# Four token tiles first, and the filter's magnitudes added on GpSimd

### Which function is being tuned?

```python
def ada_params(cond, w_mod, b_mod):
    mod = jax.nn.silu(cond) @ w_mod + b_mod
    shift, scale, gate = jnp.split(mod[:, None, :], 3, axis=-1)
...
hs = rmsnorm(xs, norm_g[i]) * (1.0 + sc_s) + sh_s      # the layer's input
...
    proj = h @ w_in
    u_a, g_a, cq, ckv, krope, g_b = jnp.split(proj, SPLIT_E, axis=-1)
    y_a = hyena(u_a, conv_w, conv_b, (f_w1, f_b1, f_w2, f_b2, f_w3), skip)
    cq = rmsnorm(cq, qg)
    ckv = rmsnorm(ckv, kvg)
...
def hyena_filters(L, w1, b1, w2, b2, w3):
    ...
    h = jnp.sin(z @ w1 + b1)
    h = jnp.sin(h @ w2 + b2)
    h = (h @ w3).reshape(L, 2, D_A)
    h = h * jnp.exp(-t * deltas)[:, None, :]                       # decay
    h = h / jnp.sum(jnp.abs(h), axis=(0, 1), keepdims=True)        # magnitudes
```

### Which lines change?

Loads: `w_lat` and four token tiles come ahead of `w_mod`, the other five tiles behind it. The modulation's columns are transposed block by block between the products. Only tiles 0 to 3 are normalised, transposed and split ahead of the first latents; the rest is placed between the latent products of tiles 0, 1 and 2. GpSimd's root takes two tiles at once.

```diff
+            sp.dma_start(w_lat_raw, T["w_lat"]).then_inc(wlat_in, 16)
+            for t in range(4):
+                x_first(t)
             for i in range(4):
                 sp.dma_start(wm[i], T["w_mod"][i]).then_inc(wm_in[i], 16)
-            sp.dma_start(w_lat_raw, T["w_lat"]).then_inc(wlat_in, 16)
-            for t in range(NT):
-                ...
+            for t in range(4, NT):
+                x_first(t)
...
+            for e in range(KT):
+                input_T(e)
+                if e >= 3:
+                    keep_busy(3, 3)
+            pe.wait_ge(wl_lo, 1)
+            latents(0, lambda n: input_T(8 + n - 12) if n >= 12 else None)
...
+            latents(1, lambda n: input_T(12 + n // 4) if n % 4 == 0 else None)
+            for t in range(2, NT):
+                latents(t, (lambda n: input_T(16 + n // 2) if n % 2 == 0 else None) if t == 2 else None)
+                lat_T(t - 2)
+            for t in (NT - 2, NT - 1):
+                lat_T(t)
...
(ScalarE; VectorE in the same order)
+            for e in range(KT):
+                layer_input(e)
+            for t in range(4, PROMPT):
+                first_square(t)
+            for e in range(KT, 2 * KT):
+                layer_input(e)
+                if e == KT + 1:
+                    latent_squares(0)
+            first_square(PROMPT)
+            for e in range(2 * KT, 3 * KT):
+                layer_input(e)
```

```diff
-        decay = [WR[:, 2048 + DA * t:2048 + DA * (t + 1)] for t in range(6)] + [VR[:, 4608:5120], SCR[:, 8832:8832 + DA], WX[:, 0:DA]]
+        decay = [VR[:, 4608:5120], SCR[:, 8832:8832 + DA]] + [WR[:, 2048 + DA * t:2048 + DA * (t + 1)] for t in range(6)] + [WX[:, 0:DA]]
...
-            dve.wait_ge(sp_v, 16 * (CA + 1))
-            dve.wait_ge(sp_x, 16 * (CA + 1))
-            dve.wait_ge(dec_in, 64)
+            dve.wait_ge(f_in, 80)
...
             for t in range(NT):
+                if t == 2:
+                    dve.wait_ge(dec_in, 32)
...
-                if t > 1:
-                    magnitude_sums(t - 2)
...
                     if s == 0 and p == 1:
+                        pe.wait_ge(f_max, NT)
+                        nc.tensor.matmul(bank[0:1, 7, :], ones[:, 0:1], f_mag[0][:, 0, :], start=True, stop=True)
+                        pe.wait_ge(f_sum, PROMPT - 1)
+                        nc.tensor.matmul(bank[0:1, 6, :], ones[:, 0:1], mag_sum, start=True, stop=True).then_inc(nrm_mm, 1)
...
+            def add_magnitudes(t):
+                pool.wait_ge(f_max, t + 1)
+                if t > 1:
+                    pool.wait_ge(f_sum, t - 1)
+                nc.gpsimd.tensor_tensor(mag_sum, mag_sum, f_mag[t % 2][:, 0, :], ALU.add).then_inc(f_sum, 1)
+
             for n, t in enumerate((0, PROMPT)):
+                if t:
+                    for m in range(1, PROMPT - 1):
+                        add_magnitudes(m)
                 even_row, odd_row = sd[0:1, t, 0, :], sd[0:1, t, 1, :]
                 ...
+            add_magnitudes(PROMPT - 1)
```

More of the change, by code:

```diff
@@ L175, in build @@
         f_r = KR_[:, 0:TOK]
-        f_mag = [split(SCR[:, 2048 + 1024 * i:3072 + 1024 * i], 2) for i in range(2)]
+        f_mag = [split(SCR[:, 5760 + 1024 * i:6784 + 1024 * i], 2) for i in range(2)]
+        mag_sum = SCR[:, 7808:8320]
         z_two = [LATS[:, 1024 + P * t:1024 + P * (t + 1)] for t in range(PROMPT)] + [fw2[:, :]]
@@ L232, in build @@
         diag = [[SCR[:, 8192:8704], SCR[:, 8704:9216]], [WR[:, 4608:5120], VR[:, 4608:5120]]]
-        junk = [H[:, 16384 + 1024 * i:16384 + 1024 * (i + 1)] for i in range(2)]
+        junk = [WX[:, :], LATS[:, 512:1536]]
         junk_l = [SCR[:, 256 * i:256 * (i + 1)] for i in range(2)]
@@ L285, in build @@
         s_mm8, s_cp8, odd_cp, pr_cp, v_spec, yp_made, z_made = (sem(n) for n in ("s_mm8", "s_cp8", "odd_cp", "pr_cp", "v_spec", "yp_made", "z_made"))
[L286 removed]
+        fh_mag, f_sum = sem("fh_mag"), sem("f_sum")
         ti_in, vx_in, i_mm, i_done = sems("ti_in", 2), sems("vx_in", 2), sem("i_mm"), sem("i_done")
[L288 removed]
+        wq_in, v_all_mm, v_all_cp = sems("wq_in", 2), sem("v_all_mm"), sem("v_all_cp")
         dg_made, dg_mm, gb_cp = sem("dg_made"), sem("dg_mm"), sem("gb_cp")
@@ L334, in out_bank, with input_bank @@
             return (3, 5, 0)[t % 3] if l else 2 * (t % 2)
+        def input_bank(e):
+            return 4 + e % 3 if e < 8 else 4 + e % 2
         def ds1(x):
@@ L395, in _ @@
                 sp.dma_start(w_raw[j], T["w_in"][j, 0]).then_inc(wr_in[j], 16)
-            fsm = [(fw3[:, :], T["f_w3"]), (tp, T["tp"]), (tpi, T["tpi"])]
+            fsm = [(fw3[:, :], T["f_w3"]), (tp, T["tp"]), (tpi, T["tpi"])] + [(decay[t], T["decay"][:, t, :]) for t in range(2)]
             for d, s in fsm:
@@ L442, in _ @@
             sp.wait_ge(wm_used, 4 + 8 * CA)
-            for a, b in ((0, 6), (6, 7), (7, 8)):
-                sp.dma_start(decay[a] if b == a + 1 else WR[:, 2048:5120], T["decay"][:, a:b, :].rearrange("p t n -> p (t n)")).then_inc(dec_in, 16)
+            sp.dma_start(WR[:, 2048:5120], T["decay"][:, 2:PROMPT, :].rearrange("p t n -> p (t n)")).then_inc(dec_in, 16)
             sp.wait_ge(d_mm, 5 * CA - 1)
@@ L449, in _ @@
             sp.dma_start(tf[0], T["tf"][0]).then_inc(tf_in[0], 16)
-            sp.dma_start(w_v, T["w_v"]).then_inc(wv_in, 16)
-            sp.wait_ge(sd_made, 4)
+            sp.dma_start(w_v, T["w_v"]).then_inc(wlat_in, 16)
+            sp.wait_ge(sd_made, 6)
             sp.dma_start(tf[1], T["tf"][1]).then_inc(tf_in[1], 16)
@@ L594, in _, with mod_columns @@
             hidden(fw1, EMB)
+            def mod_columns(n):
+                pe.wait_ge(mr_cp, n + 1)
+                for m in range(4 * n, 4 * n + 4):
+                    last = nc.tensor.matmul(bank[:, 7, 2 * m:2 * m + 2], mod_rows[:, m * P:(m + 1) * P], sel[:, :], start=True, stop=True)
+                if n == 3:
+                    last.then_inc(mod_T, 1)
+            pe.wait_ge(f_sin, 1)
+            hidden(fw2, FO)
             pe.wait_ge(cond_made, 1)
+            pe.wait_ge(consts_made, 6)
@@ L597, in _ @@
             for n in range(4):
-                if n == 1:
-                    pe.wait_ge(f_sin, 1)
-                    hidden(fw2, FO)
                 pe.wait_ge(wm_in[n], 16)
                 cond_rows_times(n, wm[n]).then_inc(wm_used, 1)
[L603 to L613, removed]
-                    pe.wait_ge(x_n, tiles[-1] + 1)
-                    for k in range(KT):
[L616 to L623, removed]
@@ L625, in _, with input_T @@
-            layer_input_T()
-            keep_busy(8, 7)
-            pe.wait_ge(h_lo, 24)
+                if n:
+                    mod_columns(n - 1)
+                    if n < 3:
+                        keep_busy(12, n - 1)
+            mod_columns(3)
+            def input_T(e):
+                ch, k = divmod(e, KT)
+                a, width = CHUNKS[ch]
+                tiles = range(a // P, (a + width) // P)
+                if k == 0:
+                    pe.wait_ge(x_n, tiles[-1] + 1)
+                if e == 0:
+                    pe.wait_ge(f_sin, 2)
+                if e >= 3:
+                    pe.wait_ge(h_full, e - 2 if e < 8 else e - 1)
+                for n, t in enumerate(tiles):
+                    last = nc.tensor.transpose(bank[:, input_bank(e), n * P:(n + 1) * P], xs[:, t, k * P:(k + 1) * P], ident[:, :])
+                last.then_inc(x_T, 1)
@@ new lines, in latents @@
+            def latents(t, between=None):
+                pe.wait_ge(h_lo, (8, 16, 24)[t // 4])
+                if t >= 2:
+                    pe.wait_ge(l_lat, t - 1)
+                for j, (a, b) in enumerate(((0, RANK), (RANK, LAT))):
+                    for k in range(KT):
+                        for n, (x, w) in enumerate(((0, 0), (0, 1), (1, 0))):
+                            last = nc.tensor.matmul(bank[:, 2 * (t % 2) + j, 0:b - a], hT[x][:, k, t * P:(t + 1) * P], w_lat[w][:, k, a:b],
+                                                    start=(k == n == 0), stop=(k == KT - 1 and n == 2), skip_group_check=True)
+                        if between:
+                            between(KT * j + k)
+                last.then_inc(l_mm, 1)
@@ L629, in _ @@
+            for e in range(KT):
+                input_T(e)
+                if e >= 3:
+                    keep_busy(3, 3)
             pe.wait_ge(wl_lo, 1)
+            latents(0, lambda n: input_T(8 + n - 12) if n >= 12 else None)
             pe.wait_ge(small_in, 16 * 6)
             for j in range(2):
-                last = nc.tensor.transpose(bank[:, 6, j * P:(j + 1) * P], ckc[:, j * P:(j + 1) * P], ident[:, :])
+                last = nc.tensor.transpose(bank[:, 7, j * P:(j + 1) * P], ckc[:, j * P:(j + 1) * P], ident[:, :])
@@ L636, in lat_T @@
                 pe.wait_ge(l_lat, t + 1)
-                if t >= 2:
+                if t:
                     pe.wait_ge(l_cp, t)
                 for j in range(4):
```

(189 more changed lines are left out.)

10 lines of the change are left out of this document (7 added, 3 removed).

### Where does the old version spend its time?

How to read it: one execution, slowest core, us unless ns; L and a number is a source line. 1 busy time by engine, 2 the same in 40 slices (tenths; PEclk the granted TensorE clock), 3 DMA queues, 4 the chain that set the end, 5 groups by cost and what they waited for, 6 DMA issues and landing times.

```text
span 1359.0 us, 16899 instructions
## 1 busy us (share of the span) xinstructions
PE 1283.2 (94%) x6360; PEld 1011.8 (74%) x6360; DVE 769.1 (57%) x1126; ACT 405.9 (30%) x711; POOL 218.7 (16%) x164
## 2 busy tenths in 40 slices
PE   6698999999988998889999999999999999999997
PEld 2597999999972445665555555578899999999886
DVE  4712465564644399677778887855423333334643
ACT  2812211111113112244344444535432111112321
POOL 1411200000002200014555544600000000000000
PEclk9799999999998999999999999999999999999999
DMA  8311234334242002320000000032121101012511
GB/s 363 135 61 42 87 112 143 136 117 160 108 162 95 0 31 101 118 106 6 2 23 6 23 0 17 17 115 85 70 76 42 40 33 33 33 34 102 208 47 62
DMA packets 32606, 106.99 MB, mean 79 GB/s; under 512 B 3979, under 2 KB 8271, under 8 KB 31152
## 3 DMA queue, kind: packets, MB, share of 16 engines
q1 hardware_dynamic: 30832, 99.30, 20.3%
q10 hardware_dynamic: 1728, 7.08, 1.4%
HBM read 89.66 MB, written 16.66 MB: 78 GB/s over the span
## 4 chain that ended last, share of the span: by engine, by line
PE 81%; DVE 10%; issue 3%; DMA 3%; ACT 2%; POOL 1%; SPq 0%; DVEq 0%; PEld 0%; POOLq 0%; ACTq 0%; PEldq 0%
PE bank L563 44%; PE bank L1000 14%; PE bank L869 6%; PE bank L894 4%; DVE amax_part L1794 2%; PE bank L762 2%; DMA SCR<-x_sample_in 2%; PE bank L1072 2%; PE bank L850 1%; DVE amax_part L1796 1%; PE bank L828 1%; PE bank L705 1%; DMA WX<-decay_in 1%; POOL ssq L2054 1%; PE bank L905 1%
## 5 line engine op out<-in xcount | busy, mean ns | idle before, releaser
L563 PE MATMUL bank<-H_r,WR_r 128*128 128x384 f32 x1728 | 352.1, 336 | 1.2 <-DVE H_r L1972 1.2
L563 PEld LDWEIGHTS bank<-H_r,WR_r 128*128 128x128 f32 x1728 | 302.9, 188 | 2.7 <-DVE H_r L1972 1.5
L563 PE MATMUL bank<-H_r,SCR_r 128*128 128x384 f32 x480 | 161.3, 336 | 0.0
L2108 POOL TENSOR_TENSOR fw<-fw,SCR 128x1024 f32<-128x1024 f32 x54 | 131.2, 2430 | 65.6 <-ACT SCR L1401 64.9
L1401 ACT ACTIVATE SCR<-bank 128x512 f32<-128x512 f32 x144 | 83.2, 597 | 108.6 <-PE bank L869 80.9
L563 PE MATMUL bank<-H_r,WX_r 128*128 128x384 f32 x384 | 100.0, 341 | 6.9 <-ACT SCR L1299 3.7
L2054 POOL TENSOR_SCALAR ssq<-ssq 128x1 f32<-128x1 f32 (+1 forms) x35 | 15.8, 452 | 552.2 <-ACT bank L1135 453.3
L563 PEld LDWEIGHTS bank<-H_r,SCR_r 128*128 128x128 f32 x480 | 90.8, 189 | 0.0
L1000 PE MATMUL bank<-KV_r 128*128 128x512 f32 x256 | 80.9, 392 | 0.0
L894 PE MATMUL bank<-SCR 128*64 128x512 f32 x288 | 78.7, 616 | 0.0
L563 PEld LDWEIGHTS bank<-H_r,WX_r 128*128 128x128 f32 x384 | 70.3, 192 | 8.4 <-ACT SCR L1299 4.6
(11 more groups left out here) (324 smaller groups left out, 2183.4 us busy)
## 6 DMA issues: line engine op xcount, KB each, us to landing
LATS<-w_mod_in SPq DMA_DIRECT2D x32, 512.0 KB, 3.3
SCR<-w_in_in SPq DMA_DIRECT2D x20, 512.0 KB, 3.6
H<-w_mod_in SPq DMA_DIRECT2D x4, 2048.0 KB, 14.2
SCR<-x_sample_in SPq DMA_DIRECT2D x16, 512.0 KB, 15.0
WR<-w_io_in SPq DMA_DIRECT2D x16, 512.0 KB, 3.3
sp_rows<-SCR SPq DMA_DIRECT2D x9, 512.0 KB, 2.6
KV<-sp_rows SPq DMA_DIRECT2D x9, 512.0 KB, 8.4
H<-w_oe_in SPq DMA_DIRECT2D x2, 2048.0 KB, 12.7
```

The source lines that it names most:

```text
L563: last = nc.tensor.matmul(out, l, r, start=(n == 0), stop=(n == len(pairs) - 1))
L2108: ptt(p_acc, pT[0] if kt == 1 else p_acc, pT[kt % 3], ALU.add).then_inc(p_added, 1)
```

### How fast was the old version?

| what | before |
|---|---|
| time, median of three runs | 1363.63 us |
| the profiled execution: time, span | 1361.13 us, 1359.0 us |
| TensorE (PE) busy, share of the span | 1283.2 us, 94% |
| VectorE (DVE), ScalarE (ACT), GpSimd (POOL) | 57%, 30%, 16% |
| mean granted TensorE clock | 0.982 |
| granted clock, 34 to 46 us; 46 to 52; 52 to 88 | 0.50; 0.65; 1.00 |
| products with the last `w_mod` block begin | 27.58 us, and take 1.89 us |
| DMA rate between 6 and 39 us | about 365 to 453 GB/s in slices of 3 us |
| filter: granted clock, 402 to 406 us; 406 to 410; 410 to 420 | 1.00; 0.82; 0.73 |
| GpSimd addition, 128 x 1024 | 2.43 us |
| first products with `fw3` (three tiles) | 399.92 to 405.34 us |

### What did the forecast say?

TensorE was taken to set the pace nearly everywhere, so only its waits count. Front 5.5 us plus filter 12 us made 17.5 us; less one for clock and downstream dependences, 1347.0 us was expected, range 1340.0 to 1356.0.

### Faster or slower?

Change in run time: -1.2%.

The changed kernel takes 1348.20 us, the median of four runs (1345.62 to 1349.41), beside 1364.17 us for the kernel before on the same chip: ratio 0.988, with a 95% interval of 0.9869 to 0.9892, or 14.7 to 17.9 us. The profiled execution took 1347.92 us, its span is 1345.9 us; that of the kernel before took 1361.13 us, 3.0 us less than its median.

A forecast was written before the change was run, and what follows sets the result against it.

The forecast's parts named there:

- 5.5 us for the front: From load to last latent product: four tiles suffice before the first latents, so latents end near 121 us instead of 127.
- 12 us for the filter: Filter: spectrum starts near 417 us instead of 432, less about 3 us that TensorE is held inside it.
- took off one: Whole kernel: one us subtracted from the 17.5 us sum for clock and dependences downstream.
- The first latents: Front: the first latent products start near 50 us instead of 69.6 us.
- Tiles 4 to 7: Latents: TensorE stalls for these token tiles, about 2.5 us.
- The prompt tile: Latents: TensorE stalls for this tile, 3 us.
- the second latent norm: Latents: TensorE stalls for this norm, 3 us.
- The end: Front: the latents end near 121 us instead of 127.
- way to slower: Latents: new stalls leave TensorE's clock at 0.5 through four tiles, costing 24 us, about 1370 us; chance of slower 0.04.
- The spectrum: Filter: the spectrum starts near 417 us instead of 432.
- GpSimd's last addition: Inside the spectrum: it comes after the prompt's row operations and holds TensorE for about 3 us.
- The pace of a tile: Filter: after the change VectorE's 1.22 + 0.69 us set it, instead of TensorE's 1.9 + 0.95 us.

The follow-up runs named there:

- The filter's part: Alone: the filter's lines changed (decay early, GpSimd adding), loads and front as in the kernel before; 1351.59 us beside 1364.03, ratio 0.9914.
- the front alone: The whole change, but the filter as in the kernel before (decay loaded late, nine sums on TensorE); 1359.62 us beside 1364.03, ratio 0.9971.

### Why was the prediction right?

**The main cause.** The filter's part carries the gain: alone it made the kernel 12.4 us faster, the front alone 4.4, the whole change 16.0. Within the filter it is that VectorE no longer waits for the last of the decay's loads before its first tile: two decay tiles lie ready long before. With all decay loaded and waited for late again, and everything else changed, only 6.4 of the 16 us were left, and VectorE waited 11.8 us again; with GpSimd's additions undone and the decay early, 13.7 were left. Whether the early place is needed is not shown: before, the decay's first load, with six tiles, landed at 404.4 us, 4.9 us before VectorE began, and a wait for that load alone was not tried.

**The sum.** The prediction added 5.5 us for the front and 12 us for the filter, took off one and came to 1347.0 us; 1348.2 was measured. The runs bear both terms out within their noise: each part alone gave 4.4 (2.3 to 5.5) and 12.4 (9.5 to 14.0) us, so that the front's term lies at the upper edge. Between the two profiled executions they are smaller, 2.8 and 10.4 us, beside an execution of the kernel before that was 3.0 us quicker than its median.

**The front, step by step.** The first latents were forecast near 50 us and start at 53.5. The last block of modulation weights is multiplied at 39.6 us, forecast 38; the transposes stand behind the modulation's columns on TensorE and begin at 43.3 us; and eight inputs took 44.0 to 53.3 us, 1.16 us each on average and not 0.95. Tiles 4 to 7 were to cost 2.5 us and cost 0.2; that the later start hid them is likely, but not shown. The prompt tile (2.0, forecast 3) and the second latent norm (2.9, forecast 3) were about right. The end, forecast at 121 us, is 121.05 us in the execution of the front part alone, whose clock held, and there it is luck in part: the first latents start 2.2 us later than forecast, and the latents take 68.9 us instead of the forecast 71. It is 124.3 us in the execution that the profile of the change shows, where the granted clock fell to 0.50 behind two waits. The prediction kept the clock as its way to slower (four tiles, 24 us); what happened is the same thing in small, about 3 us, in some executions. The Trainium skill's page "TensorE: Matmul & The Clock Gate" (section "HAM oscillation — how this bites in real kernels") says that matmuls behind a long idle wait start cold. The traces agree only in part: behind a wait of 2.63 us the clock was 0.50 in one execution, and behind one of 2.62 us it was 1.00 in another. Behind the wait of 3.35 us inside the spectrum it fell in all three executions that have one, to 0.61 to 0.66 in the stretch behind it. What decides for the shorter waits is not shown.

**The filter, step by step.** The spectrum was to start 15 us earlier in its stretch: 15.5 measured. GpSimd's last addition was to hold TensorE for about 3 us: 3.35 measured, and 1.4 us more because the products behind it ran at half clock, which was not in the sum. The pace of a tile was forecast at 1.91 us, the sum of VectorE's two operations; tiles follow each other by 1.90 us, but the figure is right by luck. The two overlap a little: back to back they followed each other by 1.74 us in the kernel before (the larger of two at 411.66 and again at 413.40 us, with the product between them). They take 1.90 us now because the larger of two takes 0.84 us instead of 0.68, as told below.

**The shares.** The prediction listed the early decay, the smaller load and VectorE's pace together and did not say what each is worth alone. The runs do: the additions on GpSimd save about 2 us once the decay is early, because TensorE's 0.95 us a tile are exchanged for a wait inside the spectrum: beside nine sums on TensorE the spectrum starts 8.1 us earlier, and 5.1 us of them come back inside it. That they would cost about 3 us there was forecast; that so little is left of them was not.

### What carries over to other kernels?

A wait for the last of several loads, in front of a loop that needs only the first of them, costs the whole queue. Giving the first pieces a place of their own and loading them with something earlier was worth 9.5 of 16 us here; try first what a wait for the first load alone gives, which was not tried here. The change still has a small one of this kind: its third tile waits until 404.3 us for the prompt tile's load, which it does not need, while the load that it needs, issued at 394.3 us, landed 7.9 us later, at 402.2. A start that is moved forward pays only what the stages behind it can follow: 15.9 us of earlier latents became 2.8 us in one execution, since transposes, and waits for norms and scaled tiles that had run ahead, now stand between the products (9.5 us) and the clock fell behind two of the waits (3.0 us); with the front part alone and the clock held, 17.2 us became 6.0. Work that leaves the bottleneck engine for a slower one is worth only what does not come back as a wait; look at what stands ahead of its last piece there.

### What was not expected of the hardware?

VectorE's `max` of two tiles in SBUF took 0.68 us on average before, and 0.84 to 1.49 us after where a GpSimd operation had begun ahead of it, in all pairs but one. The timeline of VectorE and GpSimd after:

```profile
401.23 1.26 POOL L2169 TENSOR_TENSOR H<-H 1x512 f32<-1x512 f32 x1 [258.55 <-ACT SCR L1359]
401.56 1.49 DVE L1711 TENSOR_TENSOR SCR<-SCR 128x512 f32<-128x512 f32 x1
...
410.08 1.27 POOL L2161 TENSOR_TENSOR SCR<-SCR 128x512 f32<-128x512 f32 x1 [0.62 <-DVE SCR L1711]
411.06 0.84 DVE L1711 TENSOR_TENSOR SCR<-SCR 128x512 f32<-128x512 f32 x1
```

Both end about 0.55 us after the GpSimd operation ends (402.49 and 403.05; 411.35 and 411.90), although one began 0.9 us before that end and the other 0.3: it looks as if VectorE waits for GpSimd. With the next addition 0.08 us behind each `max`, 1.27 + 0.55 + 0.08 = 1.90 us is also the time of one round of this loop. The Trainium skill's page "SBUF — State Buffer" (section "Who interferes with whom") says that a VectorE operation with two SBUF inputs and a GpSimd operation that reads SBUF exclude each other; these rows agree. One pair does not: a `max` from 405.45 us took 0.68 us, although a one-row operation of GpSimd ran from 404.47 to 405.95 us.

GpSimd's operations on one row of 512 took from 1.26 us (the first tile's addition, above) and 1.77 us (the same addition for the prompt tile, which began while a `max` ran) to 1.81 us, no less, but for 0.01 us, than its addition of 128 rows of 512 (1.27 us). A single row is no small work there, and three of them in turn stood ahead of the addition that TensorE waited for inside the spectrum.
